# Gated projection of a hybrid attention layer: weight blocks reloaded one by one, other token blocks, and weight sums on VectorE

### Which function is being tuned?

```python
h = rms_norm(x, norm_g) * (1.0 + scale) + shift
q, k, v, z_a, u_b, z_b, g_a, g_b = split(h @ w_in)          # g_a, g_b: 1024 columns each
a = combine_groups(dilated attention of q, k, v)
p = pool_mix(u_b)
ya = (a * silu(z_a)) @ w_a_out
yb = (p * silu(z_b)) @ w_b_out
m = sigmoid(g_a) * ya + sigmoid(g_b) * yb
y = x + gate * (m @ w_out)
```

### What does the change do?

The four loads of a pair's weight blocks now wait one by one, each for the `aL` that last reads its block (counts 1, 3, 4, 6 of the pair before), and not for the last. VectorE makes the four sums, behind product 1 of the pair before; ScalarE makes `aH`, GpSimd has no work in this stage. `aH` and `aL` of the next pair are spread over products 2 to 6 (`READY_AT`). The token blocks of both passes stand in other places: of pass 1, products 0 and 2 read (K1, 2) and (K2, 2), of which only the second has to be restored, so one block fewer is stored and installed. The combining stage's weights land in other pieces, and its first branch products wait for 3 and then 5 pieces and not for 4.

```diff
@@ -152,10 +152,11 @@
-    REGIONS = (((K1, 0), (0, 2), (K2, 0), (0, 3), (1, 2), (1, 3), (K2, 1)),
-               ((K1, 0), (1, 1), (K2, 0), (0, 2), (0, 3), (1, 2), (1, 3)))
+    REGIONS = (((K1, 0), (0, 2), (K2, 0), (0, 3), (1, 3), (1, 1), (K2, 1)),
+               ((K1, 2), (1, 0), (K2, 2), (0, 0), (0, 3), (1, 3), (1, 1)))
     MADE = {1: T2, 3: T3, 4: T1, 5: T4}
-    KEPT = {0: (K1, 2), 2: (K2, 2), 6: (K2, 3)}
+    KEPT = {2: (K2, 2), 6: (K2, 3)}
+    READY_AT = {2: (0, 1), 3: (2, 3), 4: (4,), 5: (5,), 6: (6,)}
     UNITS = PASSES * HK
...
@@ -389,9 +390,9 @@
                     f = s % GP
-                    if s:
-                        sp.wait_ge(g_lo, NP * s)
                     for i, (c0, kh) in enumerate(((CGA, K1), (CGA, K2), (CGB, K1), (CGB, K2))):
+                        if s:
+                            sp.wait_ge(g_lo, NP * (s - 1) + (1, 3, 4, 6)[i])
                         sp.dma_start(w4[:, i, :, :], w_in_v[:, kh * HK:(kh + 1) * HK, c0 + f * P:c0 + (f + 1) * P]).then_inc(g_landed, 16)
...
@@ -460,11 +462,9 @@
                             sp.dma_start(scn[:, :], snew_dram.rearrange("b h g -> (b h) g")).then_inc(snew_moved, 16)
-                        if s == GP - 3:
-                            install(1, 1)
                         if s == GP - 1:
-                            for i, freed in ((0, 0), (3, 1), (2, 2), (4, 3), (5, 4), (6, 5)):
-                                sp.wait_ge(g_done, NP * s + freed + 1)
+                            for i in range(1, NP):
+                                sp.wait_ge(g_done, NP * s + i)
                                 install(1, i)
@@ -489,12 +489,13 @@
                             branch_inputs(0)
-                            for i in range(4):
-                                sp.wait_ge(g_stored[i], 16 * GP)
-                            gates(0, range(4))
-                            for n in range(1, NP + 1):
-                                sp.wait_ge(g_done, NP * s + n)
+                            for n, freed in enumerate((0, 2, 4, 5, 1, 3, 6), 1):
+                                sp.wait_ge(g_done, NP * s + freed + 1)
                                 load_weights(n)
+                                if n == 2:
+                                    for i in range(4):
+                                        sp.wait_ge(g_stored[i], 16 * GP)
+                                    gates(0, range(4))
                     for i in range(4):
@@ -545,25 +546,6 @@
-                def weight_sums(s):
-
-                    pool.wait_ge(g_landed, 64 * (s + 1))
-                    if s:
-                        pool.wait_ge(g_lo, NP * s)
-                    nc.gpsimd.tensor_tensor(w4[:, 4, :, :], w4[:, 2, :, :], w4[:, 3, :, :], ALU.add).then_inc(g_sum, 1)
-                    pool.wait_ge(g_sum, 4 * s + 1)
-                    nc.gpsimd.tensor_tensor(w4[:, 2, :, :], w4[:, 0, :, :], w4[:, 2, :, :], ALU.subtract).then_inc(g_sum, 1)
-                    nc.gpsimd.tensor_tensor(w4[:, 5, :, :], w4[:, 4, :, :], w4[:, 0, :, :], ALU.subtract).then_inc(g_sum, 1)
-                    pool.wait_ge(g_sum, 4 * s + 3)
-                    nc.gpsimd.tensor_tensor(w4[:, 6, :, :], w4[:, 1, :, :], w4[:, 5, :, :], ALU.subtract).then_inc(g_sum, 1)
-                    pool.wait_ge(g_sum, 4 * s + 4)
-
-                def weight_hi(s, i):
-
-                    if s:
-                        pool.wait_ge(g_done, NP * (s - 1) + i + 1)
-                    nc.gpsimd.tensor_copy(aH[:, i, :, :], raw_of(i)).then_inc(g_hi, 1)
-
                 pool.sem_inc(w_hi, 2)
@@ -573,10 +555,6 @@
                     split_hi(n, n % 2)
-                for s in range(GS):
-                    weight_sums(s)
-                    for i in range(NP):
-                        weight_hi(s, i)
                 m["gpsimd"](pool)
@@ -713,11 +691,23 @@
-                token_lo(0, 1)
+                def weight_sums(s):
+
+                    dve.wait_ge(g_landed, 64 * (s + 1))
+                    if s:
+                        dve.wait_ge(g_lo, NP * s)
+                    nc.vector.tensor_tensor(w4[:, 4, :, :], w4[:, 2, :, :], w4[:, 3, :, :], ALU.add).then_inc(g_sum, 1)
+                    dve.wait_ge(g_sum, 4 * s + 1)
+                    nc.vector.tensor_tensor(w4[:, 2, :, :], w4[:, 0, :, :], w4[:, 2, :, :], ALU.subtract).then_inc(g_sum, 1)
+                    nc.vector.tensor_tensor(w4[:, 5, :, :], w4[:, 4, :, :], w4[:, 0, :, :], ALU.subtract).then_inc(g_sum, 1)
+                    dve.wait_ge(g_sum, 4 * s + 3)
+                    nc.vector.tensor_tensor(w4[:, 6, :, :], w4[:, 1, :, :], w4[:, 5, :, :], ALU.subtract).then_inc(g_sum, 1)
+
+                weight_sums(0)
+                for i in (1, 3, 4):
+                    token_lo(0, i)
                 for i in range(NP):
                     weight_lo(0, i)
-                for i in (3, 4, 5):
-                    token_lo(0, i)
                 for i in range(NBC):
@@ -735,10 +725,18 @@
                                                         AX.X, ALU.add).then_inc(snew_ready, 1)
-                            if s == GP - 2 and i == 3:
+                            if i == 1 and s + 1 < GS:
+                                weight_sums(s + 1)
+                            for n in READY_AT.get(i, ()) if s + 1 < GS else ():
+                                weight_lo(s + 1, n)
+                            if s == 0 and i == 2:
+                                token_lo(0, 5)
+                            if s == GP - 1 and i == 3:
                                 token_lo(1, 1)
-                            if s == GP and i < 3:
-                                token_lo(1, 3 + i)
+                            if s == GP - 1 and i == 5:
+                                token_lo(1, 3)
+                            if s == GP and i in (0, 2):
+                                token_lo(1, 4 + i // 2)
                             if s == GP and i == 4:
@@ -785,28 +783,24 @@
                                 dve.wait_ge(aTs_ready, 1)
-                            if s == GS - 2 and i in (0, 2):
-                                n = i // 2
+                            if s == GS - 2 and i in (0, 5):
+                                n = i // 5
                                 dve.wait_ge(ol_landed[n], 16)
...
                                 if i == 1:
-                                    pooling_lo()
-                                if i == 2:
+                                    dve.wait_ge(g_lo, NP * GS)
                                     sample_columns(chained)
                                     gate_a(0)
+                                if i == 2:
+                                    pooling_lo()
                                 if i == 3:
...
                                     attention_lo()
+                                if i == 5:
                                     weights_lo(2)
-                                if i == 5:
-                                    weights_lo(3)
-
-                            if s + 1 < GS and i >= 3:
-                                for n in range(0 if i == 3 else i, i + 1):
-                                    weight_lo(s + 1, n)
                     for i in range(4):
@@ -841,6 +835,13 @@
+                def weight_hi(s, i):
+
+                    act.wait_ge(g_sum, 4 * s + 4)
+                    if s:
+                        act.wait_ge(g_done, NP * (s - 1) + i + 1)
+                    nc.scalar.activation(aH[:, i, :, :], raw_of(i), ACT.Copy).then_inc(g_hi, 1)
+
                 def token_hi(p, i):
@@ -848,8 +849,11 @@
                     za_silu(q)
-                    if 7 <= q < 7 + len(MADE):
-                        token_hi(0, sorted(MADE)[q - 7])
+                    if 7 <= q < 10:
+                        token_hi(0, (1, 3, 4)[q - 7])
+                    if q >= 10:
+                        for i in range(4) if q == 10 else range(4, NP):
+                            weight_hi(0, i)
                 for i in range(NBC):
@@ -882,15 +886,17 @@
                         for i in range(NP):
+                            for n in READY_AT.get(i, ()) if s + 1 < GS else ():
+                                weight_hi(s + 1, n)
                             after_product(s, i)
-                            if s == GP - 2 and i == 1:
+                            if s == 0 and i == 1:
+                                token_hi(0, 5)
+                            if s == GP - 1 and i == 3:
                                 token_hi(1, 1)
-                            if s == GP - 1 and i == 4:
+                            if s == GP - 1 and i == 5:
                                 token_hi(1, 3)
-                            if s == GP - 1 and i == 6:
-                                token_hi(1, 4)
-                            if s == GP and i == 0:
-                                token_hi(1, 5)
+                            if s == GP and i < 2:
+                                token_hi(1, 4 + i)
```

(36 more changed lines are left out.)

### What does the profiler show before the change?

The page is one execution under the profiler, slowest core; times in us unless marked ns, Lnnn a source line. Parts: engine busy times, 40 slices in busy tenths (PEclk is TensorE's granted clock), DMA queues, the critical chain, the costliest instruction groups (busy, mean ns, idle before and its releaser), DMA issues.

```text
span 2216.9 us, 38614 instructions
## 1 busy us (share of the span) xinstructions
PE 2097.0 (95%) x13575; PEld 1992.0 (90%) x13575; DVE 1084.0 (49%) x2627; ACT 624.2 (28%) x2166; POOL 522.2 (24%) x629
## 2 busy tenths in 40 slices
PE   5999999999999999999999999988878978999999
PEld 3889999999999999999989999988867877999887
DVE  3543333334434434444323454756548757666664
ACT  4633333333333333333451111211121132111010
POOL 2222111111112111121107454444434420000000
PEclk9999999999999999999999999999989999999999
DMA  9655666664654655544427665757855475454342
GB/s 345 243 180 188 219 203 194 200 206 152 193 183 162 193 165 172 173 162 126 118 62 238 197 206 185 207 157 182 241 168 138 107 215 187 163 174 143 133 138 60
DMA packets 295036, 392.18 MB, mean 177 GB/s; under 512 B 26276, under 2 KB 251892, under 8 KB 293453
## 3 DMA queue, kind: packets, MB, share of 16 engines
q1 hardware_dynamic: 240057, 347.69, 50.1%
q10 hardware_dynamic: 54812, 42.33, 6.6%
HBM read 279.65 MB, written 198.50 MB: 216 GB/s over the span
## 4 chain that ended last, share of the span: by engine, by line
PE 75%; DVE 8%; DMA 6%; POOL 4%; SPq 3%; issue 2%; ACT 1%; ACTq 0%; DVEq 0%; POOLq 0%
PE a_pp L1074 12%; PE a_pp L1072 12%; PE a_pp L1073 12%; DMA w<-in_w_in_dram 4%; PE pp L1072 3%; PE pp L1074 3%; PE pp L1073 3%; PE c_py L1072 3%; PE c_pa L1073 3%; PE c_py L1073 3%; PE c_py L1074 3%; PE c_pa L1072 2%; PE c_pa L1074 2%; DVE aL L682 2%; PE po L1913 2%
## 5 line engine op out<-in xcount | busy, mean ns | idle before, releaser
L1072 PE MATMUL a_pp<-a_wH,hH 128*128 128x384 f32 x1520 | 527.8, 347 | 5.7 <-DVE qkv L1714 5.2
L1074 PE MATMUL a_pp<-a_wH,hL 128*128 128x384 f32 x1520 | 515.4, 339 | 0.0
L1073 PE MATMUL a_pp<-a_wL,hH 128*128 128x384 f32 x1520 | 513.6, 338 | 0.0
L1500 POOL TENSOR_TENSOR a_rs<-a_ms,a_mhalf 128x2 f32<-128x2 f32 (+1 forms) x204 | 140.5, 689 | 839.4 <-DVE a_ms L1703 839.4
L1072 PE MATMUL g_bank<-hH,aH 128*128 128x258 f32 x896 | 267.4, 298 | 55.1 <-DVE sums L709 43.6
L1072 PEld LDWEIGHTS a_pp<-a_wH,hH 128*128 128x128 f32 x1520 | 286.6, 189 | 9.7 <-ACT qkv L1598 4.4
L1703 DVE TENSOR_SCALAR a_ms<-a_ss 128x2 f32<-128x2 f32 (+1 forms) x204 | 34.5, 169 | 522.7 <-ACT a_junk L1592 522.5
L1073 PEld LDWEIGHTS a_pp<-a_wL,hH 128*128 128x128 f32 x1520 | 286.7, 189 | 0.0
L1074 PEld LDWEIGHTS a_pp<-a_wH,hL 128*128 128x128 f32 x1520 | 285.9, 188 | 0.0
L1073 PE MATMUL g_bank<-hL,aH 128*128 128x258 f32 x896 | 263.7, 294 | 0.0
L1074 PE MATMUL g_bank<-hH,aL 128*128 128x258 f32 x896 | 263.2, 294 | 0.0
(11 more groups left out here) (290 smaller groups left out, 4050.0 us busy)
## 6 DMA issues: line engine op xcount, KB each, us to landing
out_dram<-in_state_kv_w_dram SPq DMA_DIRECT2D x64, 1023.5 KB, 5.6
qkv_dram<-qkv SPq DMA_DIRECT2D x192, 192.0 KB, 2.1
qkv_in<-qkv_dram SPq DMA_DIRECT2D x192, 192.0 KB, 2.6
a_wst<-in_w_in_dram SPq DMA_DIRECT2D x38, 512.0 KB, 7.2
gl<-gT_dram SPq DMA_DIRECT2D x64, 264.0 KB, 4.0
gT_dram<-out ACTq DMA_DIRECT2D x64, 257.0 KB, 5.9
w<-in_w_in_dram SPq DMA_DIRECT2D x64, 256.0 KB, 7.1
out_dram<-in_state_kv_w_dram SPq DMA_DIRECT2D x8, 2044.0 KB, 12.6
```

Source lines behind the costliest of these rows:

```text
L1072: nc.tensor.matmul(out, sH, mH, start=(i == 0), stop=False)
L1073: nc.tensor.matmul(out, sH, mL, start=False, stop=False)
L1074: last = nc.tensor.matmul(out, sL, mH, start=False, stop=(i == len(terms) - 1))
L1500: nc.gpsimd.tensor_tensor(rs[0:rows, s % 2, :], ms[0:rows, s % 2, :], mhalf[0:rows, :], ALU.pow).then_inc(powered, 1)
```

### What were the times without the change?

| what | value |
|---|---|
| time, median of 3 | 2214.98 us (2214.28 to 2215.87) |
| the profiled execution's own time | 2218.7 us |
| its span in the profile | 2216.9 us |
| mean granted TensorE clock | 0.981 |
| PE busy / PEld / DVE / ACT / POOL | 2097.0 / 1992.0 / 1084.0 / 624.2 / 522.2 us |
| first and last start of a gate matmul (`g_bank`) | 1397.2 and 1826.0 us, 2688 of them |

### What was predicted before the run?

It took the chain of load, sums, aH and aL, not PE, to bound the gate stage's pairs. About 36 us from 14 pairs and some 30 us elsewhere, summed as about 68 us, gave 2147 us, range 2118 to 2190.

### Did it help?

New time over old: 0.9876, so faster.

The changed kernel took 2186.41 us (median of 4, 2182.39 to 2192.47) beside 2214.63 us before: ratio 0.9876, 95% interval 0.9851 to 0.9900. The profiled execution took 2182.39 us, its span is 2180.6 us (2216.9 before, in an execution of 2218.7 us).

The account below looks back on a forecast made before the run.

Parts of the forecast that it names:

- PE doesn't set the pace of a pair: Gate stage: weight loads of two pairs start 25.1 us apart, while PE needs 21.1 us for a pair's matmuls.
- The longest wait that it named: Gate stage: VectorE stood 64.7 us at aL waiting for GpSimd's aH; the change takes aH off GpSimd.
- The steady pairs: 36 us forecast: Gate stage: 22 to 23 us a pair after the change, about 14 pairs x 2.6 = 36 us gained.
- some 30 us from the change of passes, the clock and the earlier branch weights: Change of passes, clock and branch weights (8.6 us of waiting): some 30 us gained beside the pairs' gain.
- The way to the other side: Gate stage: VectorE waits at sums for late blocks, holding PSUM places; 26.5 us a pair gives 2235 us; slower 0.09.

### Why the prediction had the direction right and the size wrong

**Main cause of the outcome.** The kernel became 28 us faster (2214.63 to 2186.41 us, ratio 0.9876, interval 0.9851 to 0.9900) because the weight loads of a pair start one by one, as soon as each block is free, and not all behind the last one. With that undone alone the kernel took 2227.29 us (ratio 1.0020, 1.0008 to 1.0031, to the kernel before on the same chip): no gain. With that done alone in the kernel before it took 2180.85 us (ratio 0.9829, 0.9812 to 0.9845): the whole gain. Putting the sums or aH back on GpSimd left 0.9902 (0.9886 to 0.9919) and 0.9899 (0.9882 to 0.9915), not told apart from the change. The forecast was 2147 us, 68 us faster, with a range up to 2190 us: the direction is right, and that the time still lies inside the range is luck, since one term of the sum was too small by some 18 us and the other too large by some 48.

**What held PE.** The forecast said that PE doesn't set the pace of a pair (25.1 us where its matmuls need 21.1), since loads, sums, aH and aL follow on each other. That was right, but it didn't say which link counts. It was the start of the loads. The longest wait that it named, VectorE's behind GpSimd's aH, was the end of that chain: with the loads alone changed it fell from 65.2 to 40.3 us (64.7 in the forecast's shorter stretch), GpSimd's own wait for the loads from 214.7 to 154.3 us, PE's idle time behind VectorE's sums from 43.6 to 24.7 us, and pairs 3 to 6 ran at 20.2 to 21.4 us with sums and aH still on GpSimd.

**The steady pairs: 36 us forecast, 53.9 us measured.** The forecast counted 22 to 23 us a pair, 14 pairs by 2.6 us. Twelve pairs gained 53.9 us; six of them ran at 20.1 to 20.2 us, at PE's own speed (211 matmuls in 25 us at a clock of 1.00). Three things made the term too small. PE's need was taken as 21.1 us a pair, from 205 matmuls in 25.77 us of busy time, and so some 1 us too high. The loads were counted as setting the pace, where in pairs 2 to 7 they didn't stop PE at all. And 25.1 us, a length of the first pass, was taken for both passes: in the second the steady pairs took 27.4 us before, and they came to 23.0, as forecast.

**The step that failed: "some 30 us from the change of passes, the clock and the earlier branch weights".** It had no row of its own for most of its size and the wrong sign. Pair 1 lost 6.8 us, pair 10, the second of the new pass, 5.2, the last pair 3.7 and the combining stage 3.1; the first pair of the new pass gained 0.8. In sum 18.0 us were lost where 30 were to be won, and 53.9 - 18.0 = 35.9 us is nearly what the spans of the two profiled executions show (36.3; the medians differ by 28.2). The clock did come back in the steady pairs (1.00), but in the 25 us around the stop of pair 9, in which PE did 124 matmuls, it was 0.76. The branch weights did not help: PE's wait for them was 11.4 us and not 8.6.

**The way to the other side was real, in three places.** The forecast named it: VectorE, in its order, stands at the sums for late blocks and holds back the PSUM places. It does stand there where the loads are issued behind something else, and each time a product of PE began late: 9.66 us after the matmul before it in pair 1, 12.26 in pair 9 and 8.86 in pair 10 (1.8 of these for the sample tokens' own matmuls). In pairs 1 and 9 what came last for PE was not a PSUM place but the low part of a token block, in pair 10 the sample tokens' weighted values; both stand behind the sums in VectorE's order as the PSUM reads do. The forecast priced it for every pair or none, and it struck three. VectorE's and ScalarE's program order is what turns one late load into a stop: in pair 9 the PSUM read of product 2 ran at 1598.33 us, behind four sums that could begin only at 1595.67, and the token block's low part at 1600.32, though its high part was ready at 1587.35. The Trainium skill says the same of the engine queues (TensorE: Matmul & The Clock Gate, in the section "Architectural detail: the array is 16× 32×32, not 1× 128×128"): ScalarE's and VectorE's are strict FIFO. This trace agrees: VectorE stood 8.08 us at the first of those sums, with the token block's high part ready behind it.

**How far the stops are shown.** With the loads issued ahead of the new tokens' round trip, pair 10 fell from 31.3 to 22.1 us: that stop was the place of the loads in SyncE's order. The stop of pair 1 fell only by a third (9.66 to 6.54 us), because the keys became late in turn. That of pair 9 is only partly the place of the loads: with them put among the token blocks the sums began 5.0 us earlier in the pair (19.4 and not 24.4 us after its start), the last token block came 5.1 us later, and the pair fell from 39.7 to 34.8 us (37.8 with the change as it was); what holds the rest stays open. With all three orders changed the ratio was 0.9809 (0.9792 to 0.9825). No run put the token block's low part ahead of the sums in VectorE's order, which the trace of pairs 1 and 9 suggests.

**What the rest of the change was worth.** Beside the kernel with the loads alone, the pairs of the full change are 8.8 us shorter in pairs 2 to 8, 6.0 us in 11 to 15 and 1.5 us in 9, and 6.3, 4.7 and 5.6 us longer in 1, 10 and 16: nothing in sum in the profiled executions (gate stage 390.1 and 389.6 us). These are the fastest of four of the full change (2182.39 to 2192.47 us) and the slowest of four with the loads alone (2179.67 to 2182.55). By the ratios, 0.9876 and 0.9829 with intervals that just don't overlap, the rest of the change cost some 10 us; the two were measured on separate occasions, each against the kernel before. What made the last pair and the combining stage longer (6.8 us) was only read from the trace: product 3 of the last pair began 6.46 us after the matmul before it, 5.45 of them PE's waiting for VectorE in front of the attention output's transposes, and PE waited at the branch weights. No run took that apart.

### What carries over to other kernels?

When a load overwrites a buffer that is still being read, look first at the wait that lets it start: here one wait for the last reader of all four blocks, taken apart by itself, brought the whole gain (ratio 0.9829; 0.9876 with the rest of the change). Before work that needs a load is put into the order of an engine that PE also waits for, list each place where that load is issued behind something else (first round, change of passes, a round trip through DRAM). In this kernel each of the three became a stop of PE, and in each the granted clock fell to its lower level, for 10.2, 13.7 and 6.8 us. The longest wait in a profile can be the end of a chain: follow it back to the wait that begins it before moving work to another engine.

### What did the runs show of the hardware?

VectorE's operations on two SBUF tensors mostly take longer while GpSimd works, others do not. Groups by line of the kernel with the loads alone changed, 1397 to 1790 us, GpSimd making sums and aH:

```profile
L682 DVE TENSOR_TENSOR aL<-w,aH 128x512 fp32r<-128x512 f32 x105 | 86.7, 858 | 39.8 <-POOL aH L565 39.8
L645 DVE TENSOR_TENSOR prod<-kt,qb 128x512 f32<-128x512 f32 x24 | 20.2, 842 | 1.7 <-issue 1.7
L647 DVE TENSOR_REDUCE sc<-prod 128x4 f32<-128x512 f32 x24 | 16.5, 686 | 0.8
...
L708 DVE TENSOR_TENSOR out<-g_bank,sums 128x516 f32<-128x516 f32 x16 | 10.9, 682 | 0.0
```

aL and the scores' product, with two inputs in SBUF, took 858 and 842 ns on average. Taken apart by the trace, the 57 aL that ran at the same time as a GpSimd instruction took 1010 ns, the other 48 took 678; the product took 1167 ns in 8 and 680 in 16 cases. With GpSimd idle, in the full change, aL took 685 ns. In the kernel before, no product ran beside GpSimd, and all 24 took some 681 ns. The reduction (one input) and the sum that reads PSUM did not change. There are exceptions: two additions of the sample tokens' values on SBUF tensors took 692 ns beside GpSimd and 693 ns without it. The Trainium skill has this rule (SBUF — State Buffer, section "SBUF: two separate sides"): a VectorE operation with two SBUF inputs and a GpSimd operation that reads SBUF lock each other out of a shared port pair for the whole instruction. The trace agrees in kind.

Issuing a load can itself take long. The 60 issues of these loads in the changed kernel (min, median, max in ns):

```profile
L396 SPq DMA_DIRECT2D w<-in_w_in_dram x60: 367/414/4442, 1403.7 to 1736.4; - x60
```

The median is 0.41 us, but four issues right behind the installs of token blocks (4.44, 4.29, 0.83 and 4.43 us) took 14.1 us of SyncE's time, from 1576.3 to 1590.4 us; the DMA share was 1.00 from 1570 to 1595 us.
